# Hybrid attention and state-space layer: token halves multiplied apart, a second input map buffer, all maps on GpSimd, and a new order of gelu parts and projections

### What does this kernel compute?

```python
xn = rmsnorm(h, norm1_g);  proj = xn @ w_in           # width 768 + 512 + 2048
q, k, v, u, gates = split(proj)
attn = stick_breaking_attention(rmsnorm(q), rmsnorm(k), v)      # 4 heads of 64
y = s5_ssm(u, ...)               # 32 groups of 16 channels, 64 complex states each
g = gelu(y);  ssm = g * sigmoid(g @ w_glu + b_glu)
mixed = sigmoid(gate_a) * (attn @ w_attn_proj) + sigmoid(gate_s) * (ssm @ w_ssm_proj)
h = h + mixed @ w_o
up = causal_dwconv(rmsnorm(h, norm2_g) @ w_up)
h = h + (silu(up_gate) * up_value) @ w_down
```

### What does the change do?

- TensorE turns the first half of the tokens, multiplies unit 0 with it, turns the second half, and multiplies the rest. ScalarE and VectorE copy the first half out before they scale the second. GpSimd counts scaled weights by tile and sets three buffers to zero behind them. Four idle products stand where two stood.
- g_in has a second buffer, so that an input map waits for the transposes of two rounds before. GpSimd makes both parts of all output maps.
- VectorE makes lo of unit 17 behind the state of round 3; the second part of gelu stands behind the values and scores of unit 23; the first gated product goes to other banks and waits tile by tile; the state-space part of projection 0 goes ahead of the attention part of projection 1.

```diff
-         10: [("prep", 1), ("norm", 3), ("out_map", 2)], 11: [("readout", 0), ("state", 1)],
-         12: [("prep", 2), ("turn_v", 0), ("out_map", 3)], 13: [("readout", 1), ("state", 2)],
+         10: [("prep", 1), ("norm", 3)], 11: [("readout", 0), ("state", 1)],
+         12: [("prep", 2), ("turn_v", 0)], 13: [("readout", 1), ("state", 2)],
...
-         22: [("suffix", 2), ("gelu", 1)], 23: [("values", 2), ("scores", 3)],
+         22: [("suffix", 2)], 23: [("values", 2), ("scores", 3), ("gelu", 1)],
...
-GLU_BANKS = (0, 2, 6, 4)
+GLU_BANKS = (2, 0, 6, 4)
...
-            link(pool.memset(toep[:], 0.0))
-            link(pool.memset(decay[:], 0.0))
-            pool.memset(xst[:], 0.0).then_inc(masks_set, 1)
-            pool.wait_ge(masks_set, 3)
...
-                    ins = pool.tensor_scalar(o, o, g1[:, k:k + 1], None, ALU.mult)
-                ins.then_inc(w_scaled, 1)
+                    pool.tensor_scalar(o, o, g1[:, k:k + 1], None, ALU.mult).then_inc(w_scaled, 1)
...
-                if r:
-                    pool.wait_ge(g_t, r)
+                if r >= 2:
+                    pool.wait_ge(g_t, r - 1)
...
-                cmul(pool, link, both(g_in),
+                cmul(pool, link, both(g_in[r % 2]),
...
             input_map(1)
-            output_map(2, (1,))
+            output_map(2, (0, 1))
             input_map(2)
-            output_map(3, (1,))
             input_map(3)
+            output_map(3, (0, 1))
...
             token_squares(3)
+            turned_x(0)
             token_root(1)
             token_scale(1, 3)
-            turned_x(0)
             turned_x(1)
...
             denominator()
+            turned_x(0)
             token_rate(1)
             token_scale(2)
-            turned_x(0)
             angles()
...
-                split(unit + 2, unit % 2, tiles_of(unit + 2))
+                if unit != U_LATE_LO:
+                    split(unit + 2, unit % 2, tiles_of(unit + 2))
                 for name, i in STEPS.get(unit, []):
                     if name in steps:
                         steps[name](i)
+                if unit == U_LATE_LO:
+                    split(unit + 2, unit % 2, tiles_of(unit + 2))
...
-            idle_products(2)
+            idle_products(4)
...
-            for part in range(2):
+            def plain_half(unit, c):
+
                 for k in range(KD):
-                    turn_x(part, k)
+                    if c == 0:
+                        pe.wait_ge(w_scaled, KD * unit + k + 1)
+                    ins = pe.matmul(ps[:, 2 * unit + c, 0:HL], raw[unit][:, k * P:(k + 1) * P],
+                                    hT[:, k, c * HL:(c + 1) * HL], start=k == 0, stop=k == KD - 1)
+                if c:
+                    ins.then_inc(unit_done, 1)
+
+            for k in range(KD):
+                turn_x(0, k)
+            pe.wait_ge(xt_a, KD // 2)
+            pe.wait_ge(xt_d, KD // 2)
+            plain_half(0, 0)
+            for k in range(KD):
+                turn_x(1, k)
+            pe.wait_ge(xt_a, KD)
+            pe.wait_ge(xt_d, KD)
+            plain_half(0, 1)
+            for c in range(2):
+                plain_half(1, c)
...
-                if unit == U_GLU:
-                    pe.wait_ge(*left(unit - 1))
...
-                    pe.wait_ge(gl_set, KS)
                     for mm in range(2):
                         m = 2 * (unit - U_GLU) + mm
+                        if m == 1:
+                            pe.wait_ge(*left(unit - 1))
...
-                        ins = product(slot, mm, KS, GLU_BANKS[m], HL, (gh, gl), 0, stride=2)
+                        ins = product(slot, mm, KS, GLU_BANKS[m], HL, (gh, gl), 0, stride=2,
+                                      ready=gl_set if m == 0 else None)
...
             attention_part(0)
-            attention_part(1)
             pe.wait_ge(sl_set, KS)
             space_part(0)
+            attention_part(1)
```

More of the change, by code:

```diff
@@ L71 @@
 U_HEADS = 17
+U_LATE_LO = 15
 GATE_ORDER = (0, 1, 2, 12, 13, 14, 15, 3, 4, 5, 6, 7, 8, 9, 10, 11)
@@ L223, in hybrid_trunk @@
         v2 = alloc(mix, "v2", [P, 5, HEADS, 2 * DH], F32R)
+        maps = ExitStack()
+        g_two = alloc(maps, "g_two", [P, 2, RP, T8, GH])
+        maps.close()
         atth = alloc(mix, "atth", [P, 2, LL], F32R)
@@ L245, in hybrid_trunk @@
         decay = alloc(early, "decay", [P, PAIRS, NC])
-        g_in = alloc(early, "g_in", [P, 2, RP, T8, GH])
+        g_own = alloc(early, "g_own", [P, 2, RP, T8, GH])
+        g_in = [g_own, g_two]
         win = alloc(early, "win", [P, 2, RP * P])
@@ L356, in hybrid_trunk @@
         h_pool = sem("h_pool")
-        h_dve = sem("h_dve")
         kern_raw = sem("kern_raw")
@@ L780, in _ @@
             plain_weights(1)
+            link(pool.memset(toep[:], 0.0))
+            link(pool.memset(decay[:], 0.0))
+            pool.memset(xst[:], 0.0).then_inc(masks_set, 1)
+            pool.wait_ge(masks_set, 3)
             small()
@@ L1357, in _ @@
                                          ALU.mult, ALU.subtract).then_inc(x_ready, 1)
[L1359 to L1366, removed]
             def rounded(o, n):
@@ L1601, in evacuate @@
                 dve.tensor_copy(halves(dst, w), psum2(2 * (unit % 2), w)).then_inc(gate_late, 1)
-            steps = {"columns": columns, "out_map": out_map, "angle": angle, "turns": turns,
+            steps = {"columns": columns, "angle": angle, "turns": turns,
                      "norm": norm, "prep": prep, "state": state, "readout": readout,
@@ L1835, in prep @@
                         ins = pe.transpose(ps[:, 4 + c, i * P:(i + 1) * P],
-                                           g_in[:, c, i].rearrange("p j h -> p (j h)"), ident[:])
+                                           g_in[r % 2][:, c, i].rearrange("p j h -> p (j h)"), ident[:])
                 ins.then_inc(g_t, 1)
                 pe.wait_ge(h_pool, r + 1)
-                if r >= 2:
-                    pe.wait_ge(h_dve, r - 1)
                 for i in range(RP):
@@ L2021, in _ @@
             for unit in range(U_PLAIN):
[L2022 to L2031, removed]
+                for name, i in STEPS.get(unit, []):
+                    if name in steps:
+                        run(name, i)
             for unit in range(U_PLAIN, U_PROJ):
```

### Where does the old version spend its time?

How to read it: one execution, slowest core, us unless ns; L and a number is a source line. 1 busy time by engine, 2 the same in 40 slices (tenths; PEclk the granted TensorE clock), 3 DMA queues, 4 the chain that set the end, 5 groups by cost and what they waited for, 6 DMA issues and landing times.

```text
span 729.0 us, 13664 instructions
## 1 busy us (share of the span) xinstructions
PE 712.3 (98%) x5384; PEld 673.2 (92%) x5384; DVE 440.6 (60%) x580; ACT 329.9 (45%) x490; POOL 177.2 (24%) x184
## 2 busy tenths in 40 slices
PE   6999999999999999999999999999999999999997
PEld 3799999999999999999999999999999998888885
DVE  4686899976779656644756666665666663232221
ACT  6646545348788655334534443343444341221120
POOL 8799975920000012233010101011010100000000
PEclk9899999999999999999999999999999999999999
DMA  8155223445311133223333222233322243333331
GB/s 226 30 161 132 68 66 71 93 97 134 98 58 59 45 87 102 87 87 88 91 106 93 86 86 86 86 93 100 95 86 86 86 120 111 96 99 94 94 94 43
DMA packets 138886, 67.86 MB, mean 93 GB/s; under 512 B 23339, under 2 KB 137231, under 8 KB 138847
## 3 DMA queue, kind: packets, MB, share of 16 engines
q1 hardware_dynamic: 138687, 67.29, 33.3%
q10 hardware_dynamic: 160, 0.02, 0.0%
HBM read 61.85 MB, written 4.26 MB: 91 GB/s over the span
## 4 chain that ended last, share of the span: by engine, by line
PE 82%; DVE 9%; ACT 3%; SPq 2%; DMA 2%; issue 1%; ACTq 0%; POOL 0%; DVEq 0%
PE ps L1737 74%; PE ps L2028 2%; DVE lo L1250 1%; DMA raw<-in_w_in_dram 1%; ACT hi L854 1%; PE ps L1786 1%; DVE xst L1464 1%; SPq L617 1%; DMA stack<-in_ssm_d_dram 1%; SPq L515 1%; PE ps L1907 1%; PE ps L1965 1%; SPq L608 1%; PE ps L1867 1%; PE ps L1872 1%
## 5 line engine op out<-in xcount | busy, mean ns | idle before, releaser
L1737 PE MATMUL ps<-xh,hi 128*128 128x258 f32 (+1 forms) x1088 | 222.5, 285 | 1.3 <-DVE lo L1250 0.8
L854 ACT ACTIVATE hi<-raw 128x1024 fp32r<-128x1024 f32 (+2 forms) x102 | 111.5, 1093 | 247.4 <-PE ps L1737 238.7
L1250 DVE TENSOR_TENSOR lo<-raw,hi 128x1024 fp32r<-128x1024 f32 (+2 forms) x102 | 137.6, 1349 | 138.9 <-ACT hi L854 138.3
L1737 PE MATMUL ps<-xh,lo 128*128 128x258 f32 (+1 forms) x1088 | 220.3, 284 | 0.0
L1737 PE MATMUL ps<-xl,hi 128*128 128x258 f32 (+1 forms) x1088 | 219.5, 283 | 0.0
L1737 PEld LDWEIGHTS ps<-xh,hi 128*128 128x128 f32 x1088 | 169.0, 190 | 2.7 <-DVE lo L1250 1.0
L1737 PEld LDWEIGHTS ps<-xh,lo 128*128 128x128 f32 x1088 | 169.1, 190 | 0.0
L1737 PEld LDWEIGHTS ps<-xl,hi 128*128 128x128 f32 x1088 | 169.0, 189 | 0.0
L837 POOL TENSOR_TENSOR cv<-cv 128x512 f32<-128x512 f32 x22 | 28.4, 1293 | 230.1 <-DVE cv L1695 230.1
L1684 DVE TENSOR_TENSOR ut<-ps,rb 128x516 f32<-128x516 f32 x44 | 30.6, 696 | 65.9 <-PE ps L1737 65.9
L1737 PE MATMUL ps<-ah,hi 128*128 128x512 f32 x176 | 70.4, 400 | 0.0
(11 more groups left out here) (293 smaller groups left out, 1001.7 us busy)
## 6 DMA issues: line engine op xcount, KB each, us to landing
raw<-in_w_up_dram SPq DMA_DIRECT2D x88, 256.0 KB, 3.1
raw<-in_w_in_dram SPq DMA_DIRECT2D x52, 256.0 KB, 3.4
raw<-in_w_down_dram SPq DMA_DIRECT2D x16, 384.0 KB, 3.4
raw<-in_w_down_dram SPq DMA_DIRECT2D x16, 320.0 KB, 3.9
raw<-in_w_o_dram SPq DMA_DIRECT2D x16, 256.0 KB, 3.0
xtok<-in_x_dram SPq DMA_DIRECT2D x4, 512.0 KB, 5.5
raw<-in_w_ssm_proj_dram SPq DMA_DIRECT2D x8, 256.0 KB, 2.8
out_dram<-yt SPq DMA_DIRECT2D x8, 256.0 KB, 2.4
```

Of the source, the lines that this page charges most:

```text
L854: act.activation(hi[slot][:, 0:n * P], raw[slot][:, 0:n * P], ACT.Copy)\
L1250: dve.tensor_tensor(lo[slot][:, 0:n * P], raw[slot][:, 0:n * P], hi[slot][:, 0:n * P].bitcast(F32), ALU.subtract)\
L1737: ins = pe.matmul(o, weights[w], acts(a, c), start=start and i == 0, stop=stop and i == 2)
```

### What were the times without the change?

| what | value |
|---|---|
| median of three executions | 730.23 us (727.78 to 730.58) |
| profiled execution, its time and its span | 730.67 us, 729.0 us |
| busy: PE, VectorE, ScalarE, GpSimd | 98%, 60%, 45%, 24% |
| share of PE in the chain that ended last | 82% |
| mean granted clock of TensorE | 0.992 |

### What happened to the run time?

About level: a run takes 0.37% more time than it did.

The changed kernel took 731.55 us (median; 729.88 to 736.17), the kernel before, measured beside it, 730.58 us (727.62 to 731.93). The ratio is 1.0037, with a 95% interval from 1.002 to 1.0054: slower by about 0.4%. The profiled execution took 731.07 us with a span of 729.4 us, only 0.4 us more than the span before. The executions of one kernel fall into groups by their clock: seven of the 20 of the changed kernel had a mean granted clock of 0.986 to 0.988 and took 733.69 to 736.17 us, the others had 0.992 to 0.995 and took 729.88 to 732.28 us.

A forecast was written before the change was run, and what follows sets the result against it. TensorE, busy for 98% of the span, was taken to bound the kernel. The terms summed as 730.2 - 2.0 + 2.0 - 1.6 = 728.6 us, with a range of 723.5 to 733.5 us.

The forecast's parts named there:

- The start: clock kept, -2.0 us: At the start: clock staying up brings back two to four us, falling loses about 0.5; put at -2.0 us.
- The middle: +2.0 us: First state to last readout: GpSimd's filled idleness slows VectorE, about 3.5 us new waiting less 1.5 saved, +2.0 us.
- Six operations of the first state: On VectorE, in GpSimd's former idle stretch: some six operations stretch by 0.5 to 0.9 us each.
- The saved waits: In the middle: 1.5 us saved; most of the 1.1 us wait for xst goes, the last readout getting its state earlier.
- The end of the projections, -1.6 us: End of the projections: waits for att_sum (0.5 us) and mb (0.6 us) go, with an equal lo wait, -1.6 us.
- The way to the slower side: GpSimd's filled gaps slow VectorE through three rounds, five or six us new waits, clock falls anyway: 735 us; slower 0.17.

### Why was the prediction wrong: a wait was priced without what follows it?

The change was forecast to end at 728.6 us, a little faster, and measured 731.55 us against 730.58, ratio 1.0037 (1.002 to 1.0054), a little slower. The main cause of the outcome lies in the state-space model's first two rounds. TensorE came to the first readout, the step that uses VectorE's states, 4.2 us before they were there, and after that wait it ran at 1.2 GHz for about ten microseconds; VectorE, slowed by GpSimd, stayed late up to the second readout. VectorE's first state took 15.8 us beside a GpSimd that worked throughout, and 6.15 us with the same instructions when GpSimd was held back for that time. With GpSimd held back so, and with most of its late output maps left out, the same TensorE program took 722.28 us; in the profiled executions it was 8.6 us ahead by the second readout.

- *The start: clock kept, -2.0 us.* The mechanism was right and the size too small. In the profiled executions the granted clock from 14 to 16 us rose from 0.67 to 1.00, and unit 3 began 4.2 us earlier. But the multiplication between the transposes gave next to nothing of its own: with the maps changed alone, the old start at a full clock reached unit 2 at 34.23 us, against 34.25 with the new one. The kernel before, too, has executions in which the clock hardly falls: seven of 23 had a mean granted clock of 0.997 or more and took 727.15 to 729.17 us, so there the start's gain seems to reach the end. No profile of such an execution shows why.
- *The middle: +2.0 us, as 3.5 of new wait less 1.5 saved.* This is the step that failed. The new wait was foreseen with its cause, and was 4.2 us. What the sum left out is what follows a wait: the way from the first readout to the next round's prep took 15.35 us, and 10.76 at a full clock with no wait, 4.6 us more. It left out VectorE's second state, too, which took 13.2 us instead of 11.5: with the clock held up by idle products TensorE had to wait 2.4 us for it, so that much of the slow stretch was hidden behind it. It also added the start's gain as if the end could have it. Before the change TensorE had no slack to that state (it was done at 110.21 us, and the readout began at 110.36), so coming 4.2 us earlier is worth nothing unless the state comes earlier, too; it began 4.2 us earlier and was stretched from 11.45 to 15.8 us. From 4.2 us ahead, TensorE was 2.5 us behind at the last readout: the middle cost 6.7 us, not 2.0.
- *What stretched.* Six operations of the first state were to take 0.5 to 0.9 us longer each. Four did, by about 1.0 us each (from 0.43 to 1.45 us for an addition and a subtraction, from 0.7 to 1.7 and 1.8 us for two scans); the four that read PSUM did not stretch. The second buffer was held to be what fills GpSimd's pause; with the new start alone, and one buffer, the pause was 0.18 us instead of 4.11, and the state took 14.7 us.
- *The saved waits.* The wait of 0.9 us before the prep of round 2 and the 0.7 us at the second readout did go. The 1.1 us at the last readout did not: the state was ready 0.9 us before that readout, but now the transfer of the taps was waited for, 1.1 us, which the forecast did not count.
- *The end of the projections, -1.6 us.* This held: the waits for att_sum, for lo and the longer one for mb are gone, and the way from the last readout to the end was 2.1 us shorter (562.3 against 564.5 us).
- *The way to the slower side* had the right parts, GpSimd's filled gaps and several microseconds of new waits, but the clock that "falls anyway" was the one at the start. The start was fast, and that is what made TensorE come early; the new start alone took 730.56 us against 730.5, with a wait of 2.8 us at the first readout and a slow clock behind it.

Holding the clock up in that one wait was not enough. With idle products there the median was 734.78 us. In a profiled execution of 738.58 us the clock stayed at full speed up to the second readout, but TensorE then waited 2.4 us for VectorE there, and the clock fell behind that wait, where nothing hid it. The clock does cost time in itself: with GpSimd held back, four executions at a mean granted clock of 0.996 to 0.999 took 725.89 to 727.69 us and six at 0.993 to 0.995 took 728.88 to 730.49. What stays open is the share of the second buffer and that of the moved output map; neither was tried without the other. It was not tried either to give the maps a place where they disturb neither the states nor the preps.

### What carries over to other kernels?

When the busiest engine gets earlier, look for the next step where it takes data from an engine with no slack: there the gain can end, and if the other engine's work is only moved earlier, beside a neighbour that slows it, the gain turns into a wait. Price a wait of TensorE with the slow stretch behind it, and ask which later wait hides that stretch. An idle pause of GpSimd can be what gives VectorE its speed; filling it moves the cost to VectorE.

### What did the runs show of the hardware that was not expected?

- VectorE's operations with two inputs in SBUF (264 or 260 elements per partition) took 0.43 us beside an idle GpSimd and 1.2 to 1.7 us beside a working one, scans 0.7 and 1.7 to 1.8 us; the state as a whole 6.15 and 15.8 us. Those that read PSUM kept 0.42 us.
- The clock fell behind short pauses: after 1.43 us of idleness and a run of transposes at the start of the kernel before, and after 0.8 us before the last readout with GpSimd held back. But not always: behind the same wait of 0.8 us it stayed at 1.00 in the run with less work on GpSimd, and behind 1.1 us at the last readout of the changed kernel too. In the changed kernel it stayed at 0.50 until about 120 us though TensorE was busy throughout from 112 us on.
- The old start was met with a full and with a half clock in two profiled executions, 3.1 us apart at unit 2 (34.23 and 37.36 us). A slow stretch of much the same length, about ten microseconds, cost 4.6 us behind the first readout.
